# Experts' weights loaded as one contiguous piece per partition, with the normed rows and gated units stored in the matching order

## The chip, the cores and the metric

The kernel runs on one core of a Trainium2 chip. The metric is the device time of one launch in microseconds (us). Everything is float32. The engines are TensorE (PE, with its weight loads shown as PEld), VectorE (DVE), ScalarE (ACT), GpSimd (POOL) and SyncE (SP). Transfers between HBM and the on-chip memory (SBUF) are moved by 16 DMA engines, which share the work of queues that SP, ACT and POOL feed.

## The reference

One step of a small hybrid model on 640 tokens of width 1024 (512 "sample" tokens and 128 "prompt" tokens). A token-mixing part (retention, attention, a state space model, three gates, an output projection) is followed by a mixture of experts:

```
h2   = rms(x) * norm2_g * (1 + scale2) + shift2          # 640 x 1024
p    = softmax(h2 @ w_router + b_router)                 # 16 experts in 4 groups; best group, top 2 in it
hid  = silu(h2 @ w_gate[e]) * (h2 @ w_up[e])             # 1024 -> 512 for each chosen expert
x    = x + gate2 * sum_e weight[e] * (hid @ w_down[e])   # 512 -> 1024
y    = rms(x) * final_norm_g
```

Each expert has w_gate and w_up of 1024 x 512 and w_down of 512 x 1024, 2 MB each, so the 48 matrices of 16 experts are 100.7 MB. A matrix product over 1024 (or 512) inner columns is the same sum whatever order the inner columns are taken in, as long as both operands use one order.

## The kernel before, in words

The program is one hand-ordered stream of instructions for each engine, joined by semaphores. The part ahead of the experts (projections, retention, attention, merge) fills the first 845 us and is not touched.

**Output projection and routing (about 845 to 938 us).** The order on PE is written out in `OUT_STEPS` (L557): `project_out` of a 128-token tile in two halves, then `turn_rows` (eight 128x128 transposes of that tile's normed rows), `logits`, `rank`, and `pick`, which gathers the first expert's rows by a matmul. On DVE, `residual` adds the projection to x, `normed(t)` (L2231) makes tile t's normed rows NROWS with two instructions over 1024 columns (for the last tile, two instructions over each half of 512), and `choose_group`, `choose_first`, `choose_second`, `places` and `expert_order` do the routing. ACT sums squares ahead of `normed`. POOL stores the normed rows and scatters them to `scratch_x` (`spread`, L2836), one region of rows for each expert; `pos_out` counts the scatters.

**Experts (about 938 to 1251 us).** The tokens' choices are packed into 13 tiles of 128 rows: `MOE_GROUPS` is S Q S Q S Q S. An S tile belongs to one large expert. A Q is three tiles of 96 rows of their own expert plus 32 rows of a fourth expert shared by the three, so its matmuls are done in four column strips of 32 (L1133, 64 instructions in a unit), those of an S tile whole (L1129, 16 instructions in a unit). One unit (gate, up, or both halves of down) is 8 inner blocks of 128 by 512 columns, or 2 halves of 4 blocks. Block k multiplies the transposed rows COLS[:, :, k, :] with w[:, k, :]. For a tile, PE transposes the rows that POOL has fetched into ROWS2 (`slot_rows`, L1112), runs gate and up, transposes the gated units HID (`slot_turn`, L1150) and runs down. ACT takes the tanh of gate (L1662), DVE makes HID in two instructions (`slot_gate` L2442, `slot_up` L2448). Four matrices of a Q's gates come first, then four of its ups, then four of its downs; `MOE_STEPS` interleaves an S tile with the Q that follows.

**Weights.** SP loads the 48 matrices, numbered j = 0 to 47 in the order of use, into a ring of 7 homes of 2 MB (`load_weights` L1319, `home_free` L1330). Matrices 0 to 2 (the first S) are loaded before the routing is known; matrix 3 and later are chosen by the routing, so SP waits for `expert_order` (L1341), which ends at 938 us. From then on SP waits until the home of matrix j - 7 has been read by its last tile, then issues matrix j. Matrices 18 and 19 are the first that the second Q's gate needs, 33 and 34 those of the third Q. In each home, partition p holds rows p, p + 128, p + 256, ... of the matrix: each DMA is 128 x 8 rows of 2 KB (gate, up) or 128 x 4 rows of 4 KB (down):

```
sp.dma_start(home, src.rearrange("(k p) c -> p k c", p=P)).then_inc(slot_in[j % RING], 16)
```

**End (1251 to 1282 us).** The last tile's rows are spread back by PE, DVE adds the gathered rows, normalises, and SP stores.

`general_passes` is a loop for token counts that overflow the 13 tiles; it is in the program and does no work in this run.

Of the kernel before, what the change touches and what calls it, by code (L numbers as in the profile page):

```python
# [8 lines left out]
ALU = mybir.AluOpType  # L9
# [3 lines left out]
P = 128  # L13
D = 1024
KD = D // P
SAMPLE, PROMPT = 512, 128
T = SAMPLE + PROMPT
NT = T // P
# [28 lines left out]
def build(nc, a, STOP=99):  # L47
# [188 lines left out]
    X2 = Region(4 * T).take(NT, D)  # L236
    BCG1 = Region(4 * T + 5120).take(2, D)
    BCSH = Region(4 * T + 7680).take(2, D)
    BCSC = Region(4 * T + 10240).take(2, D)
# [16 lines left out]
    THB = PROW  # L256
# [10 lines left out]
    WR = r.take(KD, NE)  # L267
# [40 lines left out]
    HID = r.take(3, 512)  # L308
# [7 lines left out]
    RING = len(W_HOME)  # L316
    W_UP = [x.rearrange("p (k c) -> p k c", k=KD) for x in W_HOME]
    W_DOWN = [x.rearrange("p (k c) -> p k c", k=4) for x in W_HOME]
    WG, WU, WD = [W_UP[0], W_UP[3]], [W_UP[1], W_UP[4]], [W_DOWN[2], W_DOWN[5]]
    TH = THB[:, 0]  # L320
# [14 lines left out]
    banks = ctx.enter_context(nc.psum_tensor("banks", [P, 8, 512], F32))  # L335
# [50 lines left out]
    route_in, h2_ready, h2_out, zero_out = sem("router_inputs_in"), sem("normed_row_ready"), sem("normed_row_stored"), sem("slots_zeroed")  # L386
    routing, exp_ready, pos_out = sem("routing_stage"), sem("router_exponentials"), sem("rows_in_slots")

    slot_in = [sem(f"expert_weights_in{j}") for j in range(RING)]
    row_in = [sem(f"slot_rows_in{b}") for b in range(2)]  # L390
    row_t, col_d, col_a = sem("slot_rows_turned"), sem("slot_columns_by_vector"), sem("slot_columns_by_scalar")
    gu_full, gu_free, th_ready = sem("gate_or_up_full"), sem("gate_or_up_emptied"), sem("gate_tanh")
# [10 lines left out]
    gate_full, up_full, hid_ready, hid_step = sem("gate_full"), sem("up_full"), sem("hidden_ready"), sem("hidden_step")  # L403
# [10 lines left out]
    def engine_tools(eng, step):  # L414

        count = [0]

        def done(ins):
            count[0] += 1
            ins.then_inc(step, 1)
            eng.wait_ge(step, count[0])

        def going(ins):
            count[0] += 1
            ins.then_inc(step, 1)
        return done, going, lambda: count[0]
# [6 lines left out]
    def at_least(eng, s, n):  # L436

        if not isinstance(n, int) or n > 0:
            eng.wait_ge(s, n)
# [73 lines left out]
    blocks = [(w_ada, D, 512 * n, 512) for n in ADA_FIRST]  # L513
# [111 lines left out]
    def _(pe):  # L625
# [94 lines left out]
        def turn_x(t):  # L720
            pe.wait_ge(xn_ready, t + 1)
            for half in range(2):
                transposes(vec, [X[:, t, P * k:P * k + P] for k in range(4 * half, 4 * half + 4)])

        def begin(_):
            pe.wait_ge(rows_in, 80)
            out = vec.open(pe)
# [515 lines left out]
    def _(sp):  # L1243
# [52 lines left out]
        for t in range(NT):  # L1296
            src = a["x_sample"][0, P * t:P * (t + 1), :] if t < NS else a["x_prompt"][0]
# [4 lines left out]
        while n_loaded[0] < FIRST_LAST_BLOCK:  # L1302
            load_block()
        sp.wait_ge(gates_used, 5)
        sp.dma_start(WR, a["w_router"].rearrange("(k p) e -> p k e", p=P)).then_inc(route_in, 16)
        sp.dma_start(BR, a["b_router"].rearrange("(o e) -> o e", o=1).broadcast_to([P, NE])).then_inc(route_in, 16)
        sp.dma_start(KM, a["k_moe"]).then_inc(route_in, 16)
        load_block()
# [4 lines left out]
        def load_weights(j, e):  # L1313

            which = WEIGHTS[j][0]
            home = (W_DOWN if which == "down" else W_UP)[j % RING]
            src = a[weight_name[which]][0]
            src = src[0] if e is None else src[bass.ds(e, 1)].rearrange("o r c -> (o r) c")
            sp.dma_start(home, src.rearrange("(k p) c -> p k c", p=P)).then_inc(slot_in[j % RING], 16)  # L1319

        def home_free(j):

# [21 lines left out]

        def gate_up_in(n, m, e, b):
            at_least(sp, up_full, n - 1)
            sp.dma_start(WG[b], a["w_gate"][0][e].rearrange("(k p) c -> p k c", p=P)).then_inc(slot_in[3 * b], 16)
            sp.dma_start(WU[b], a["w_up"][0][e].rearrange("(k p) c -> p k c", p=P)).then_inc(slot_in[3 * b + 1], 16)

        def down_in(n, m, e, b):  # L1350
            sp.wait_ge(dn1, NTILES + n - 1)
            sp.dma_start(WD[b], a["w_down"][0][e].rearrange("(k p) c -> p k c", p=P)).then_inc(slot_in[3 * b + 2], 16)

        def sp_pass(r):
            if not isinstance(r, int):
# [378 lines left out]
    def _(dve):  # L1734
        vec = Bank(0, 4, full_d, free_d, LATE_ROWS)
        done, going, steps_so_far = engine_tools(dve, dve_step)
        V_ = nc.vector
        tt, ts, stt, cp = V_.tensor_tensor, V_.tensor_scalar, V_.scalar_tensor_tensor, V_.tensor_copy
# [342 lines left out]
        for t in range(NT):  # L2081
            src = vec.take(dve)
# [12 lines left out]
        for d, t in KV_ORDER:  # L2095
            src = vec.take(dve)
# [10 lines left out]
        for t in range(NT):  # L2107
# [5 lines left out]
            src = vec.take(dve)  # L2113
# [17 lines left out]
        src = vec.take(dve)  # L2131
        vec.give(cp(KTT[:, 0:512], src))
        src = vec.take(dve)
# [4 lines left out]
        for i in range(4 * NT):  # L2138
            t, b = i // 4, i % 4
            n = 5 if t < NS else 1  # L2140
# [35 lines left out]
        for n in range(2):  # L2176
            ns = slice(512 * n, 512 * n + 512)
            for branch in range(3):
                for t in range(NT):
                    dst, tg = MER[:, t, ns], TG[3 * n + branch][:, t, :]  # L2180
                    src = vec.take(dve)
# [38 lines left out]
        def root(t, sums):  # L2220

            mean, half, y, u = (small[:, b + t:b + t + 1] for b in (8, 32, 16, 24))
            done(ts(mean, sums, 1.0 / D, EPS, ALU.mult, ALU.add))
            done(ts(y.bitcast(I32), mean.bitcast(I32), -0.5, float(0x5f3759df), ALU.mult, ALU.add))
            done(ts(half, mean, -0.5, None, ALU.mult))
            for _ in range(3):
                done(ts(u, y, y, half, ALU.mult, ALU.mult))
                done(stt(y, u, 1.5, y, ALU.add, ALU.mult))
            return y

        def normed(t):  # L2231
            s, h = 0 if t < NS else 1, NROWS[:, t, :]
            dve.wait_ge(sq_ready, len(ROOT_PARTS) + t + 1)
            y = root(t, small[:, t:t + 1])
            if t == 0:
                dve.wait_ge(bc_in, 48)
            for cols in (slice(512, D), slice(0, 512)) if t == NT - 1 else (slice(0, D),):
                done(stt(h[:, cols], X2[:, t, cols], y, BCSC[:, s, cols], ALU.mult, ALU.mult))
                tt(h[:, cols], h[:, cols], BCSH[:, s, cols], ALU.add).then_inc(h2_ready, 1)

        def columns_in(t):
            src = vec.take(dve)
# [188 lines left out]
        def slot_columns(t):  # L2431
# [2 lines left out]
                dve.wait_ge(gu_full, unit_of["up", t - 4] + 1)  # L2434
            cp(COLS[:, t % 4, 0:4, :], banks[:, 0 if t else 6, :].rearrange("p (a b) -> p a b", a=4)).then_inc(col_d, 1)

        def slot_gate(t):
            n, u = nth["gate", t], unit_of["gate", t]
            dve.wait_ge(th_ready, n + 1)
            if t >= 3:  # L2440
                dve.wait_ge(hid_t, nth["turn", t - 3] + 1)
            stt(HID[:, t % 3, :], THB[:, n % 2, :], 1.0, banks[:, (2, 3, 7)[u % 3], :], ALU.add, ALU.mult).then_inc(gu_free, 1)  # L2442

        def slot_up(t):
            u = unit_of["up", t]
            dve.wait_ge(gu_free, u)
            dve.wait_ge(gu_full, u + 1)
            tt(HID[:, t % 3, :], HID[:, t % 3, :], banks[:, (2, 3, 7)[u % 3], :], ALU.mult).then_inc(gu_free, 1)  # L2448

        def slot_gain(t):  # L2450
            done(stt(GAIN, GAIN_P, PROMPT_ROW[:, t:t + 1], BCG2[:, 0, :], ALU.mult, ALU.add))
# [100 lines left out]
        def dve_expert(n, m, e, b, prev, nxt):  # L2552
            dve.wait_ge(th_ready, NTILES + n + 1)
            dve.wait_ge(hid_t, NTILES + n - 1)
            stt(HID[:, b, :], TH, 1.0, banks[:, 2, :], ALU.add, ALU.mult).then_inc(hid_step, 1)
            if nxt:
                columns_of(*nxt)
            dve.wait_ge(hid_step, n + 1)
            dve.wait_ge(up_full, n + 1)
            tt(HID[:, b, :], HID[:, b, :], banks[:, 3, :], ALU.mult).then_inc(hid_ready, 1)  # L2560
            if prev:
                rows_out(*prev)

# [41 lines left out]
        mean, y, u = (small[:, b:b + NT] for b in (8, 16, 24))  # L2605
# [369 lines left out]
```

## Time and profile before

| | us |
|---|---|
| median of 3 runs | 1283.51 (1283.16 to 1284.45) |
| profiled execution, its own time | 1284.14 |
| span of the profiled execution | 1282.40 |
| PE busy in the span | 1195.0 |
| DVE busy in the span | 546.9 |

The profile is of one execution. Its times count from the first instruction; the span leaves out 1.74 us of the execution's own time. A view by windows gives, for a stretch, how long each engine was busy, the granted TensorE clock (1.00 is 2.4 GHz, 0.50 is 1.2 GHz), the busy share of the 16 DMA engines (it can pass 1 a little) and what they moved in GB/s. A busy PE means that matmuls were in flight, not that it ran at its peak.

### The profile page before, as it was taken

The page shows a single profiled execution, that of the slowest core. Times are in us where ns is not written, and L with a number is a line of the kernel's source. Part 1 is how long each engine was busy: PE and PEld are TensorE (multiplying, and loading weights), DVE is VectorE, ACT ScalarE, POOL GpSimd, SP SyncE. Part 2 cuts the span into 40 slices and gives each one's busy share as a digit, 9 for nine tenths or more (in the row PEclk, how much of TensorE's full clock was granted, in tenths as well). Part 3 has the DMA queues.
Part 4 walks back from the last instruction along what each step waited for, and adds up shares of the span by engine and source line. Part 5 has one row for each costly group of instructions (what it writes and reads, how often), then busy time and mean ns, then how long its engine had stood idle before and what let it go on. Part 6 is the DMA issues. An engine that isn't in the chain of part 4 may idle for free. (4 is left out here: it accounts for less than half of the span.)

```text
span 1282.4 us, 15065 instructions
## 1 busy us (share of the span) xinstructions
PE 1195.0 (93%) x5900; PEld 584.1 (46%) x5900; DVE 546.9 (43%) x1255; ACT 217.6 (17%) x533; POOL 219.2 (17%) x329
## 2 busy tenths in 40 slices
PE   3989999999999999999999999999879989999993
PEld 2446554464856544544444444445643333333331
DVE  5585737839445413323212223344771321121246
ACT  3111021203353322222210100101100000000001
POOL 3029100010079430000000122420120000000030
PEclk9899998999999999999999999999889999999997
DMA  9432410140322090110212557661189999999982
GB/s 322 168 128 21 89 66 22 66 65 2 106 78 86 1 360 1 66 54 12 66 33 99 211 190 276 223 248 49 76 309 366 401 371 369 388 366 389 388 301 85
DMA packets 94158, 221.73 MB, mean 173 GB/s; under 512 B 7464, under 2 KB 9272, under 8 KB 93568
## 3 DMA queue, kind: packets, MB, share of 16 engines
q1 hardware_dynamic: 78000, 173.37, 37.7%
q0 software_dynamic: 14128, 41.01, 10.5%
q10 hardware_dynamic: 1952, 6.31, 1.2%
q8 instruction: 49, 0.80, 0.3%
q14 instruction: 29, 0.24, 0.1%
HBM read 190.19 MB, written 28.38 MB: 170 GB/s over the span
## 5 line engine op out<-in xcount | busy, mean ns | idle before, releaser
L886 PE MATMUL banks<-wring,HT 128*128 128x512 f32 x480 | 216.0, 597 | 0.0
L1133 PE MATMUL banks<-REG 128*32 128x512 f32 x1008 | 177.3, 596 | 1.8 <-DMA REG<-w_gate 1.8
L673 PE MATMUL banks<-wring,HT 128*128 128x512 f32 (+1 forms) x400 | 160.4, 561 | 0.5 <-ACT REG L1449 0.5
L1026 PE MATMUL banks<-wring,REG 128*128 128x512 f32 x320 | 139.4, 594 | 1.5 <-DVEq L433 1.5
L886 PEld LDWEIGHTS banks<-wring,HT 128*128 128x128 f32 x480 | 87.8, 191 | 95.4 <-issue 93.0
L673 PEld LDWEIGHTS banks<-wring,HT 128*128 128x128 f32 x400 | 76.7, 194 | 78.9 <-issue 75.8
L1026 PEld LDWEIGHTS banks<-wring,REG 128*128 128x128 f32 x320 | 60.1, 190 | 78.2 <-issue 76.2
L1133 PE MATMUL banks<-wring,REG 128*32 128x512 f32 x432 | 80.7, 622 | 3.6 <-DMA REG<-w_gate 3.6
L1133 PEld LDWEIGHTS banks<-REG 128*32 128x32 f32 x1008 | 47.3, 110 | 68.9 <-issue 66.9
L1048 PE MATMUL banks<-wring,REG 128*128 128x512 f32 x160 | 69.7, 593 | 0.0
L2145 DVE TENSOR_REDUCE REG<-banks 128x1 f32<-128x640 f32 (+1 forms) x40 | 26.8, 712 | 72.5 <-PE banks L967 72.5
L649 PE MATMUL banks<-ident,REG 128*128 128x128 f32 x250 | 37.9, 306 | 21.1 <-ACT REG L1419 7.7
L1133 PE MATMUL banks<-HT,REG 128*32 128x512 f32 x288 | 56.4, 593 | 0.0
L2151 DVE COPY REG<-banks 128x640 f32<-128x640 f32 (+1 forms) x40 | 26.9, 713 | 54.3 <-PE banks L977 54.3
L2442 DVE SCALAR_TENSOR_TENSOR REG<-HT,banks 128x512 f32<-128x512 f32 x13 | 8.9, 688 | 90.1 <-ACT HT L1662 89.9
L649 PEld LDWEIGHTS banks<-ident,REG 128*128 128x128 f32 x250 | 31.9, 157 | 33.1 <-ACT REG L1419 7.8
L1048 PEld LDWEIGHTS banks<-wring,REG 128*128 128x128 f32 x160 | 29.9, 190 | 35.4 <-issue 35.4
L1129 PE MATMUL banks<-REG 128*128 128x512 f32 x96 | 42.6, 596 | 1.4 <-ACT REG L1669 1.4
L1519 ACT ACTIVATE REG<-banks 128x512 f32<-128x512 f32 x30 | 17.8, 596 | 152.0 <-PE banks L886 152.0
L2469 DVE TENSOR_TENSOR REG<-banks,REG 128x512 f32<-128x512 f32 x24 | 16.6, 692 | 58.0 <-PE banks L1133 32.6
L752 PE MATMUL banks<-wring,HT 128*128 128x512 f32 x80 | 39.5, 652 | 1.4 <-DVE HT L1913 1.4
L1133 PEld LDWEIGHTS banks<-wring,REG 128*32 128x32 f32 x432 | 21.1, 114 | 38.0 <-issue 38.0
(406 smaller groups left out, 1512.4 us busy)
## 6 DMA issues: line engine op xcount, KB each, us to landing
wring<-w_in SPq DMA_DIRECT2D x11, 2048.0 KB, 7.7
REG<-w_down SPq DMA_DIRECT2D x10, 2048.0 KB, 18.1
REG<-w_gate SPq DMA_DIRECT2D x9, 2048.0 KB, 25.1
HT<-w_ada SPq DMA_DIRECT2D x8, 2048.0 KB, 8.1
REG<-w_up SPq DMA_DIRECT2D x8, 2048.0 KB, 20.0
wring<-w_up SPq DMA_DIRECT2D x7, 2048.0 KB, 16.0
scratch_x<-REG POOLq DMA_DIRECT2D x17, 512.0 KB, 10.4
wring<-w_gate SPq DMA_DIRECT2D x4, 2048.0 KB, 17.6
```

The source lines that it names most:

```text
L649: last = nc.tensor.transpose(out[:, P * j:P * j + P], src, ident[:])
L673: last = mm(out[:, 0:cols], HT[:, k, P * t:P * t + P], w[:, k, 0:cols], start=k == 0, stop=k == KD - 1)
L752: last = mm(outs[t], HT[:, k, P * t:P * t + P], w[:, k, :], start=k == 0, stop=k == KD - 1)
L886: last = mm(chan.bank(), HT[:, k, P * (i % NT):P * (i % NT) + P], gate[1][:, k, :], start=k == 0, stop=k == KD - 1)
L1026: last = mm(out, x[:, k, P * t:P * t + P], w[:, k, :], start=k == 0, stop=k == 3)
L1048: last = mm(out, MERT[:, k, P * t:P * t + P], out_w[n][1][:, k, :], start=k == 0, stop=k == KD - 1)
L1129: last = mm(out, columns(k), ws[0][:, k, cols], start=k == 0, stop=k == ks - 1)
L1133: last = mm(out[js, :], columns(k)[:, js], ws[j == 3][:, k, cols], start=k == 0, stop=k == ks - 1)
L1519: chan.give(A(TG[GATE_ORDER[i // NT]][:, i % NT, :], src, ACT.Tanh, scale=0.5))
L2145: V_.tensor_reduce(AMAX[:, half:half + 1], flat[:, 1024 * half:1024 * half + P * n], AX.X, ALU.max, negate=True).then_inc(s_max[half], 1)
L2151: cp(PT[half][:, 0:n, P * b:P * b + P], flat[:, 1024 * half:1024 * half + P * n].rearrange("p (c q) -> p c q", c=n)).then_inc(pt_ready[hal ...
L2469: done(tt(OUT[:, n % 2, ns], banks[:, 5 + half, :], GAIN[:, ns], ALU.mult))
```

## The change

Partition p of a home now holds neighbouring rows of the matrix: rows 8p to 8p + 7 of w_gate and w_up, rows 4p to 4p + 3 of w_down. In HBM these are 16 KB in one run, and in SBUF too, so that each of the 128 partitions of a DMA is one piece of 16 KB. The router's matrix is loaded in the same order (512 bytes for a partition in place of 8 times 64 bytes). Inner block k then holds rows k, 8 + k, 16 + k, ..., so the rows that are multiplied with it must be in that order: `normed` writes column 8c + k of the normed row to place 128k + c, reading x, scale and shift eight columns (32 bytes) apart, and `slot_gate` and `slot_up` write unit 4c + k to place 128k + c, reading the tanh (SBUF) and the gate and up results (PSUM) four columns (16 bytes) apart. What they write is contiguous in each block. The number of instructions on every engine stays the same. The general passes get the same edits.

```diff
-        sp.dma_start(WR, a["w_router"].rearrange("(k p) e -> p k e", p=P)).then_inc(route_in, 16)
+        sp.dma_start(WR, a["w_router"].rearrange("(p k) e -> p k e", p=P)).then_inc(route_in, 16)
...
-            sp.dma_start(home, src.rearrange("(k p) c -> p k c", p=P)).then_inc(slot_in[j % RING], 16)
+            sp.dma_start(home.rearrange("p k c -> p (k c)"), src.rearrange("(p k) c -> p (k c)", p=P)).then_inc(slot_in[j % RING], 16)
...
+        by_block = lambda v: v.rearrange("p (c k) -> p k c", k=KD)
...
-            for cols in (slice(512, D), slice(0, 512)) if t == NT - 1 else (slice(0, D),):
-                done(stt(h[:, cols], X2[:, t, cols], y, BCSC[:, s, cols], ALU.mult, ALU.mult))
-                tt(h[:, cols], h[:, cols], BCSH[:, s, cols], ALU.add).then_inc(h2_ready, 1)
+            h = h.rearrange("p (k c) -> p k c", k=KD)
+            for ks in (slice(4, KD), slice(0, 4)) if t == NT - 1 else (slice(0, KD),):
+                x, scale, shift = (by_block(v)[:, ks, :] for v in (X2[:, t, :], BCSC[:, s, :], BCSH[:, s, :]))
+                done(stt(h[:, ks, :], x, y, scale, ALU.mult, ALU.mult))
+                tt(h[:, ks, :], h[:, ks, :], shift, ALU.add).then_inc(h2_ready, 1)
...
+        hid_blocks = lambda v: v.rearrange("p (c k) -> p k c", k=4)
+        blocks = lambda v: v.rearrange("p (k c) -> p k c", k=4)
...
-            stt(HID[:, t % 3, :], THB[:, n % 2, :], 1.0, banks[:, (2, 3, 7)[u % 3], :], ALU.add, ALU.mult).then_inc(gu_free, 1)
+            stt(blocks(HID[:, t % 3, :]), hid_blocks(THB[:, n % 2, :]), 1.0, hid_blocks(banks[:, (2, 3, 7)[u % 3], :]), ALU.add,
+                ALU.mult).then_inc(gu_free, 1)
...
-            tt(HID[:, t % 3, :], HID[:, t % 3, :], banks[:, (2, 3, 7)[u % 3], :], ALU.mult).then_inc(gu_free, 1)
+            tt(blocks(HID[:, t % 3, :]), blocks(HID[:, t % 3, :]), hid_blocks(banks[:, (2, 3, 7)[u % 3], :]), ALU.mult).then_inc(gu_free, 1)
```

## Rows read from the trace of the kernel before

**Rows 1.** The page's first part: busy time, share of the span, instructions of each engine.
```profile
PE 1195.0 (93%) x5900; PEld 584.1 (46%) x5900; DVE 546.9 (43%) x1255; ACT 217.6 (17%) x533; POOL 219.2 (17%) x329
```
**Rows 2.** Windows: busy PE, PEld, DVE, ACT, POOL, granted clock, DMA share, GB/s.
```profile
900.00:950.00 50.00, 41.56 (x190) 28.95 (x189) 38.02 (x164) 4.49 (x9) 10.92 (x13) 0.90 0.45 166
950.00:1000.00 50.00, 43.13 (x305) 16.35 (x308) 14.90 (x39) 4.13 (x7) 4.41 (x9) 0.90 1.05 363
1050.00:1100.00 50.00, 44.87 (x324) 16.19 (x326) 8.29 (x12) 3.54 (x6) 1.57 (x3) 0.93 1.03 370
```
**Rows 3.** Waits of PE, 940 to 1260: total us, times, longest.
```profile
PE banks L1112 <- DMA REG<-scratch_x: 6.2, 2, 5.2
PE banks L1133 <- DMA REG<-w_gate: 5.4, 2, 3.6
PE banks L1150 <- DVE REG L2448: 0.9, 1, 0.9
```
**Rows 4.** PE in order of time around both waits for weights: start, us, what, idle before.
```profile
1054.63 0.74 PE L1169 MATMUL banks<-ident,REG 128*128 128x128 f32 x5 [0.83 <-DVE REG L2435]
1058.98 1.07 PE L1133 MATMUL banks<-wring,REG 128*32 128x512 f32 x3 [3.61 <-DMA REG<-w_gate]
...
1068.25 0.66 PE L1150 MATMUL banks<-ident,REG 128*128 128x128 f32 x4
...
1153.44 7.08 PE L1133 MATMUL banks<-REG 128*32 128x512 f32 x64 [1.76 <-DMA REG<-w_gate]
1160.44 0.66 PE L1150 MATMUL banks<-ident,REG 128*128 128x128 f32 x4
```
**Rows 5.** SP's waits, 938 to 1212; landing of L1319's issues at 1038, then 1136.
```profile
SPq L1319 <- PE banks L1133: 112.1, 14, 14.1
...
DMA to landing us min/median/max: 20.4/23.2/26.0
...
DMA to landing us min/median/max: 17.0/17.0/17.0
```
**Rows 6.** Windows as in Rows 2: ups in flight, then downs.
```profile
970.00:978.00 8.00, 7.31 (x25) 3.36 (x20) 2.58 (x3) 1.14 (x2) 0.00 (x0) 1.00 1.05 388
1002.00:1014.00 12.00, 12.00 (x116) 3.81 (x112) 5.08 (x16) 0.60 (x1) 0.00 (x0) 1.00 1.03 409
```
**Rows 7.** The page's third part: a queue's packets, MB, share of 16 engines.
```profile
q8 instruction: 49, 0.80, 0.3%
```
**Rows 8.** Groups of DVE by shape: busy us, mean ns, idle before.
```profile
L2238 DVE SCALAR_TENSOR_TENSOR REG<-REG,small 128x1024 f32<-128x1024 f32 x4 | 5.1, 1284 | 0.1
L2239 DVE TENSOR_TENSOR REG<-REG 128x1024 f32<-128x1024 f32 x4 | 4.9, 1225 | 0.1
L2239 DVE TENSOR_TENSOR REG<-REG 128x512 f32<-128x512 f32 x2 | 1.4, 692 | 0.1
L1757 DVE TENSOR_SCALAR REG<-REG 128x16 f32<-128x16 f32 x4 | 0.7, 175 | 0.1
L1925 DVE SCALAR_TENSOR_TENSOR REG<-REG 128x16 f32<-128x16 f32 x1 | 0.2, 167 | 0.0
L2278 DVE TENSOR_TENSOR REG<-REG 128x12 f32<-128x12 f32 x4 | 0.4, 175 | 1.6 <-ACT REG L1635 1.6
```
**Rows 9.** DVE and PE in order of time around the last two normed tiles.
```profile
898.20 1.22 DVE L2239 TENSOR_TENSOR REG<-REG 128x1024 f32<-128x1024 f32 x1
...
900.42 1.04 PE L649 MATMUL banks<-ident,REG 128*128 128x128 f32 x8
...
914.89 0.66 PE L649 MATMUL banks<-ident,REG 128*128 128x128 f32 x4 [3.07 <-DVE REG L2239]
```
**Rows 10.** First fetched rows at PE; landing of L1677's stores at 1121, 1128 and 1229.
```profile
957.34 1.97 PE L1112 MATMUL banks<-ident,REG 128*128 128x128 f32 x8 [5.19 <-DMA REG<-scratch_x]
...
DMA to landing us min/median/max: 7.2/7.2/7.2
...
DMA to landing us min/median/max: 7.7/7.7/7.7
...
DMA to landing us min/median/max: 2.6/2.6/2.6
```

More of the change, by code:

```diff
@@ L1346, in gate_up_in @@
             at_least(sp, up_full, n - 1)
-            sp.dma_start(WG[b], a["w_gate"][0][e].rearrange("(k p) c -> p k c", p=P)).then_inc(slot_in[3 * b], 16)
-            sp.dma_start(WU[b], a["w_up"][0][e].rearrange("(k p) c -> p k c", p=P)).then_inc(slot_in[3 * b + 1], 16)
+            sp.dma_start(WG[b].rearrange("p k c -> p (k c)"), a["w_gate"][0][e].rearrange("(p k) c -> p (k c)", p=P)).then_inc(slot_in[3 * b], 16)
+            sp.dma_start(WU[b].rearrange("p k c -> p (k c)"), a["w_up"][0][e].rearrange("(p k) c -> p (k c)", p=P)).then_inc(slot_in[3 * b + 1], 16)
         def down_in(n, m, e, b):
             sp.wait_ge(dn1, NTILES + n - 1)
-            sp.dma_start(WD[b], a["w_down"][0][e].rearrange("(k p) c -> p k c", p=P)).then_inc(slot_in[3 * b + 2], 16)
+            sp.dma_start(WD[b].rearrange("p k c -> p (k c)"), a["w_down"][0][e].rearrange("(p k) c -> p (k c)", p=P)).then_inc(slot_in[3 * b + 2], 16)
         def sp_pass(r):
@@ L2554, in dve_expert @@
             dve.wait_ge(hid_t, NTILES + n - 1)
-            stt(HID[:, b, :], TH, 1.0, banks[:, 2, :], ALU.add, ALU.mult).then_inc(hid_step, 1)
+            stt(blocks(HID[:, b, :]), hid_blocks(TH), 1.0, hid_blocks(banks[:, 2, :]), ALU.add, ALU.mult).then_inc(hid_step, 1)
             if nxt:
@@ L2559, in dve_expert @@
             dve.wait_ge(up_full, n + 1)
-            tt(HID[:, b, :], HID[:, b, :], banks[:, 3, :], ALU.mult).then_inc(hid_ready, 1)
+            tt(blocks(HID[:, b, :]), blocks(HID[:, b, :]), hid_blocks(banks[:, 3, :]), ALU.mult).then_inc(hid_ready, 1)
             if prev:
```

## The prediction

> **What bounds the kernel now.** I read the totals first: PE is busy for 93% of the span, DVE for 43% [rows 1]. PE's own work is the same after the change, so only its idle time and its slow-clock time can move, and only in the two stages that the diff touches. The windows come next [rows 2]: from 900 to 950 us PE is busy 41.56 of 50 with the DMA engines half idle, so that stage waits for DVE's routing chain; from 950 on the DMA engines are full (share 1.03 to 1.05), while PE loses 6.9 us in 950 to 1000 and 5.1 us in 1050 to 1100. The expert stage is therefore two nearly equal streams, PE's matmuls and the weights' transfers, and the question is which ends last at each place.
>
> PE's waits in that stage say it [rows 3]: 6.2 us for the first two fetched tiles of rows, 5.4 us for w_gate, 0.9 us for the last gated units. In order of time [rows 4] the weight waits are two: 3.61 us up to 1058.98 and 1.76 us up to 1153.44, each at the first gate of a Q. The first one costs more than itself. That unit runs from 1058.98 to the next transpose at 1068.25, 9.27 us, where the same 64 instructions after the second wait take 1153.44 to 1160.44, 7.00 us. The window around it has a mean clock of 0.93 [rows 2]: after idling 0.83 and 3.61 us, PE was granted the lower level (1.2 GHz) for a while. So the first wait is worth 3.61 + 2.27 us, the second 1.76, together 7.64 us.
>
> Why are these matrices late? Matrix 19 was issued at 1038 and landed 20.4 us later, matrix 34 at 1136 and landed after 17.0 [rows 5]. One matrix alone moves in about 5.4 us (below), so 12 to 15 us of each is other matrices ahead in the queue: it is the rate of the transfers, not the moment of issue. SP itself waits 112.1 us for homes that PE still reads [rows 5], so the stream can be caught up; it is never more than 7 homes ahead.
>
> **The change, part by part.** *The weight transfers.* Beside rows of 2 KB (ups) the engines move 388 GB/s, beside rows of 4 KB (downs) 409 [rows 6], both at full share. A matrix of 2,097,152 bytes takes 5.41 us and 5.13 us. No row shows pieces of 16 KB from HBM at this load. Bounds: at the low end the longer piece gives nothing (388; a loss is a rival below), and the nearest row, 4 KB, gives 409. The two rows also give an estimate beyond: per DMA engine a 2 KB row takes 84.5 ns and a 4 KB row 160.2 ns, so 75.7 ns for each 2 KB and 8.7 ns for each row; 16 KB then takes 614 ns, 427 GB/s or 4.92 us a matrix. I take that, as the only difference between the rows is the length of the piece, and give the sum at 409 beside it.
>
> The savings add up as long as the queue never runs dry, and at 1038 it had 15 us in it. Up to matrix 19, 17 matrices pass (3 to 19: 12 gates and ups, 5 downs): 12 x 0.49 + 5 x 0.21 = 6.9 us. Matrix 19 lands at 1052.1, before PE asks at 1055.37 (1054.63 + 0.74), so the wait goes, and with it the slow clock: after 1.76 us of idling at 1153 the unit kept full speed, and here 0.83 us is left. Up to matrix 34, 32 pass (22 and 10): 22 x 0.49 + 10 x 0.21 = 12.9 us, landing at 1140.5; PE, 5.9 us earlier, asks at 1145.8. That wait goes too. Homes don't undo this: matrix 34's home comes free with PE, 5.9 us earlier, near 1130, and 4.1 us of queue and 4.9 us of its own still end near 1139 to 1140. At 409 the numbers are 3.4 and 6.2 us: 0.2 us of the first wait and about 1.2 of the second stay, and the gain is 6.2 in place of 7.6.
>
> *The first fetched rows.* PE's 5.19 us before 957.34 [rows 10] hang on scatters and row loads that share the engines with the first three matrices. A 512 KB store took 2.6 us alone and 7.2 beside weights in 2 KB rows, 7.7 with a matrix of 4 KB rows among them [rows 10]: the wait of some 5 us is about that of one matrix, and hardly depends on the length of its rows. I take no change, within 1.5 us either way.
>
> *Normed rows.* Eight instructions over 1024 columns (1284 and 1225 ns) and four over 512 now read 32 bytes apart [rows 8]. Contiguous, DVE takes (1225 - 692) / 512 = 1.04 ns a column. The strided reads that the trace shows are short: 16 elements, one operand 32 bytes apart (L1925), 167 ns against 175 for 16 contiguous (L1757); 12 elements with both operands 16 bytes apart (L2278), 175. At half rate they would take 192 and about 184. I take nothing. The upper bound is half rate: +1.07 us for each long instruction, +0.53 for each short one. Tiles 0 to 2 would be hidden behind PE's projections. Tile 3 is ready at 899.42 and turned from 900.42 [rows 9], so 1.0 of its 2.13 us is hidden; tile 4's four instructions, for which PE already waits 3.07 us, would cost all of 2.13.
>
> *Gated units.* 26 instructions over 512 read SBUF and PSUM 16 bytes apart; no row shows such a PSUM read. PE waits for one of them only, the last [rows 3]; the others are covered by the next units' matmuls. At half rate: +0.53 us. Together the upper bound of the strides is 1.1 + 2.1 + 0.5 = 3.8 us. Here a rule of the Trainium skill speaks against the change: "Advanced Engine Details and Errata", section Memory Cachelines, says that SBUF reads want at least two hits in a line of 16 bytes, PSUM contiguous pairs of float32, and that a new line for each access pays. By that rule the strides cost and the rival below decides; the short rows disagree so far, and none is long enough to settle it.
>
> *The rest.* The router's matrix lands earlier, but is wanted only at the first logits, 50 us after its issue: nothing. SP issues fewer pieces; it was waiting for homes anyway.
>
> Sum: 1284.14 (the profiled execution's own time, 0.63 above the median) - 7.64 = 1276.5; against the median, 1283.51 - 7.64 = **1275.9, say 1276**.
>
> **The rivals.** *Strided reads run at half rate*: tile 3, tile 4 and the last tile cost 3.8 us, 1279.7. For it: the long instructions have no precedent. Against it: the short rows [rows 8]. This is what the skill's cacheline rule would do here.
>
> *The pieces are moved as before*, cut to 2 KB on the way or limited by something else than their count: no gain, 1283.5. Against it: 409 beside 388, and the instruction queue's packets average 0.80 MB / 49 = 16 KB [rows 7], so such packets exist.
>
> *Small transfers wait for pieces instead of bytes*: matrices 3 to 5 are then all in the engines ahead of the last scatter, 14.8 us in place of 5.4. The first rows come 9.4 us later and eat the gain: 1285. Against it: 7.7 beside 7.2. The Trainium skill ("DMA: Bandwidth & Descriptors", Queues, rings and completion order) has engines switch queues only after a whole packet of descriptors; by it longer descriptors lengthen this wait, and 7.7 beside 7.2 agrees only weakly.
>
> *Slower*: pieces of 16 KB move slower than the old mix, because each engine then reads from and writes to one partition's place for long. Break-even is the mean of the old mix, (30 x 5.41 + 15 x 5.13) / 45 = 5.32 us or 394 GB/s. At 370, 5.67 us a matrix, 32 matrices take 22 x 0.26 + 10 x 0.54 = 11.1 us longer up to the second wait, and PE waits for them: about 1295. No row excludes it; the step from 2 KB to 4 KB points the other way.
>
> **How the numbers follow.** Forecast (409 GB/s or more, strides free) 62%, near 1276 (1273.5 to 1278); half-rate strides 13%, 1279.7; no faster pieces 7%, 1283.5; small transfers late 8%, 1285; slower pieces 10%, 1290 and more. The measurement tells about 0.2%, 2.6 us: faster means under 1280.9. The first two cases are faster (75%); no faster pieces and most of the late transfers are the same (13%); slower is 12%. A range of 1273.5 to 1283 holds the first two and a part of the third.
>
> **What the profile after would show.** Right: windows of weights at 409 to 430 GB/s; no wait of PE for w_gate, or under 1.5 us; clock 1.00 in the second Q; L2238 and L2448 at their old durations. Wrong: L2238 near 2.3 us (strides); PE's wait for the first rows over 10 us (small transfers); weight windows under 394 GB/s with longer waits for w_gate (slower pieces).

## The result and the profile after

The change made the kernel slower: 1292.02 us (median of 4 runs, 1290.74 to 1292.75) against 1283.34 us for the kernel before on the same chip; ratio 1.0071, 95% interval 1.0058 to 1.0083. The prediction said 1276 us, range 1273.5 to 1283. The profiled execution after took 1291.89 us, its span 1290.1 us, 7.7 us more than the span before.

TensorE's and ScalarE's work is what it was [rows 1]; VectorE has 12.9 us more, and the weights' queue far fewer and larger packets (78,000 before). From the page's first and third parts:

```profile
PE 1196.2 (93%) x5900; PEld 585.0 (45%) x5900; DVE 559.8 (43%) x1255; ACT 217.5 (17%) x533; POOL 219.8 (17%) x329
...
q1 hardware_dynamic: 42288, 173.37, 35.9%
```

The windows of after answer to [rows 2]. The columns are as there: busy PE, PEld, DVE, ACT, POOL, granted clock, DMA share, GB/s.

```profile
880.00:900.00 20.00, 18.54 (x66) 11.76 (x67) 7.05 (x19) 1.75 (x3) 0.53 (x1) 0.83 0.07 27
...
900.00:950.00 50.00, 39.97 (x183) 28.47 (x182) 38.83 (x145) 3.90 (x8) 10.98 (x12) 0.86 0.36 137
950.00:1000.00 50.00, 33.78 (x174) 14.15 (x176) 18.97 (x61) 3.53 (x6) 4.64 (x9) 0.80 0.86 314
1050.00:1100.00 50.00, 48.48 (x301) 19.42 (x297) 10.80 (x14) 4.14 (x7) 2.57 (x5) 1.00 1.00 384
...
1020.00:1030.00 10.00, 10.00 (x96) 3.04 (x88) 5.08 (x16) 0.60 (x1) 0.00 (x0) 1.00 1.01 431
```

From 950 to 1000 PE is busy 9.4 us less than before, while from 1050 to 1100 it has gained 3.6 us and full clock. So the change gave something late and took more early. The last row answers to [rows 6]: the weights did move faster, 431 GB/s in a stretch with few other transfers.

The waits of PE in the two stages (total us, times, longest; the first two rows 845 to 945, the third 940 to 1260):

```profile
PE banks L649 <- DVE REG L2243: 5.9, 3, 3.8
...
PE banks L1065 <- issue: 1.6, 1, 1.6
...
PE banks L1112 <- DMA REG<-scratch_x: 15.5, 2, 10.5
```

The wait for w_gate [rows 3] is gone. The wait for the first fetched rows grew from 6.2 to 15.5 us, and there is a new one at the logits. PE in order of time (start, duration, what, idle before):

```profile
881.46 3.07 PE L1065 MATMUL banks<-REG 128*128 128x16 f32 x16 [1.65 <-issue]
884.37 1.95 PE L649 MATMUL banks<-ident,REG 128*128 128x128 f32 x8
886.11 8.38 PE L1048 MATMUL banks<-wring,REG 128*128 128x512 f32 x16
...
903.63 1.10 PE L649 MATMUL banks<-ident,REG 128*128 128x128 f32 x8 [0.49 <-DVE REG L2243]
...
918.93 0.66 PE L649 MATMUL banks<-ident,REG 128*128 128x128 f32 x4 [3.83 <-DVE REG L2243]
921.13 1.11 PE L649 MATMUL banks<-ident,REG 128*128 128x128 f32 x4 [1.54 <-DVE REG L2243]
...
943.62 7.10 PE L1129 MATMUL banks<-HT,REG 128*128 128x512 f32 x16 [2.08 <-DVE REG L2439]
...
968.11 1.97 PE L1112 MATMUL banks<-ident,REG 128*128 128x128 f32 x8 [10.52 <-DMA REG<-scratch_x]
975.09 1.97 PE L1112 MATMUL banks<-ident,REG 128*128 128x128 f32 x8 [5.02 <-DMA REG<-scratch_x]
...
1070.22 0.74 PE L1169 MATMUL banks<-ident,REG 128*128 128x128 f32 x5 [0.83 <-DVE REG L2439]
...
1077.89 0.66 PE L1150 MATMUL banks<-ident,REG 128*128 128x128 f32 x4
```

The same place in the trace of before, for the second logits, the turn and the projection behind them:

```profile
882.21 1.93 PE L1065 MATMUL banks<-REG 128*128 128x16 f32 x16
883.99 1.07 PE L649 MATMUL banks<-ident,REG 128*128 128x128 f32 x8
884.89 7.03 PE L1048 MATMUL banks<-wring,REG 128*128 128x512 f32 x16
```

The last two rows of after are those around the unit that stood at the first wait of [rows 4]. The unit follows its transposes at once, and 7.67 us pass from their start to its end; before it was 13.62 us (1054.63 to 1068.25).

VectorE's groups by shape (busy us, mean ns of one) answer to [rows 8]. L2242 and L2243 are the normed rows, L2449 and L2456 the gated units; the first row is the gated units' first instruction in the kernel before:

```profile
L2442 DVE SCALAR_TENSOR_TENSOR REG<-HT,banks 128x512 f32<-128x512 f32 x13 | 8.9, 688 | 90.1 <-ACT HT L1662 89.9
...
L2449 DVE SCALAR_TENSOR_TENSOR REG<-HT,banks 128x512 f32<-128x512 f32 x13 | 14.3, 1100 | 81.8 <-ACT HT L1662 81.6
L2456 DVE TENSOR_TENSOR REG<-REG,banks 128x512 f32<-128x512 f32 x13 | 8.9, 687 | 61.2 <-PE banks L1133 50.1 <-PE banks L1129 11.0
L2242 DVE SCALAR_TENSOR_TENSOR REG<-REG,small 128x1024 f32<-128x1024 f32 x4 | 8.3, 2083 | 0.1
L2243 DVE TENSOR_TENSOR REG<-REG 128x1024 f32<-128x1024 f32 x4 | 8.1, 2016 | 0.1
```

The long strided reads cost about 0.80 us more each (2083 for 1284, 2016 for 1225). L2449 reads the tanh in SBUF and the product in PSUM, both 16 bytes apart, and takes 1100 ns in place of 688. L2456 reads only PSUM with that step, and takes 687 as before. So the price is on SBUF (e6 below reads the tanh in order and the product with the step).

The small transfers (issue to landing, the median of twelve stores, then the minimum, median and maximum of the same stores; the last row is that of before):

```profile
scratch_out<-REG ACTq DMA_DIRECT2D x12, 512.0 KB, 11.3
...
DMA to landing us min/median/max: 2.6/11.3/14.1
...
DMA to landing us min/median/max: 2.6/7.2/9.6
```

A store that is alone still lands in 2.6 us; the median of the twelve, eleven of them beside weights, is 11.3 in place of 7.2.

**Where the 7.7 us are.** Three stretches separate the parts of the change. A: from the first logits (the start of the first group of 16 of L1065) to gate 0. B: from gate 0 to the turn of the second fetched tile (the second group of L1112). C: from there to the end of the span. For after, A = 943.62 - 870.17, B = 975.09 - 943.62, C = 1290.1 - 975.09; for before, the starts in its trace are 872.48, 938.17 and 960.30.

| us | A | B | C | median, ratio to before (95% interval) |
|---|---|---|---|---|
| before | 65.69 | 22.13 | 322.10 | |
| after | 73.45 | 31.47 | 315.01 | 1292.02, 1.0071 (1.0058 to 1.0083) |
| difference | +7.76 | +9.34 | -7.09 | |

The sum is +10.0 us; 2.3 us less stand in the span, because the profiled execution of after came to its first logits 2.31 us earlier. Over the fourteen traces of this study that moment lies between 870.16 and 872.48 us, and 2.1 of the 2.31 us were there 90 us earlier, ahead of anything that the change touches. So the end of one execution is uncertain by that much, and the stretches are compared instead.

### The profile page after: what moved, and what is told of

Its sections match the earlier page's. It is cut to its first block and busy times, and to the rows that moved or that the text cites. A ratio compares the mean times of both kernels' runs of the same rounds, so it can differ in the third digit from the quotient of the medians.

```text
span 1290.1 us, 15065 instructions
## 1 busy us (share of the span) xinstructions
PE 1196.2 (93%) x5900; PEld 585.0 (45%) x5900; DVE 559.8 (43%) x1255; ACT 217.5 (17%) x533; POOL 219.8 (17%) x329
## 5 line engine op out<-in xcount | busy, mean ns | idle before, releaser
L2449 DVE SCALAR_TENSOR_TENSOR REG<-HT,banks 128x512 f32<-128x512 f32 x13 | 14.3, 1100 | 81.8 <-ACT HT L1662 81.6
## 6 DMA issues: line engine op xcount, KB each, us to landing
wring<-w_gate SPq DMA_DIRECT2D x4, 2048.0 KB, 11.8
```

## The experiments

Theory T: three separate terms. Long pieces end the waits for w_gate (C), strided reads of SBUF by VectorE delay the routing stage (A), and long pieces keep back the small transfers that share the engines with them (B). Times of before in the ratios are those of the runs shared with each kernel. In e1 to e4, e8 and e10 to e12 one side of the inner order is left as it was, so the experts multiply columns by rows that don't belong together; the work is the same in kind and amount. (In e10 and e11 that holds for the router too, so those tokens may go to other experts; the tiles, the instructions and the bytes stay the same.)

**e1: strides alone** (the change with the old loads of `load_weights`):

```diff
-            sp.dma_start(home.rearrange("p k c -> p (k c)"), src.rearrange("(p k) c -> p (k c)", p=P))...
+            sp.dma_start(home, src.rearrange("(k p) c -> p k c", p=P))...
```

> The changed kernel with the weights loaded in the old order and rows of 2 KB (the router in the new order, so the routing is the same; the experts' inner order no longer fits, which this run leaves so). Theory T (three separate terms: strided SBUF reads, a wait of small transfers for one long piece each, a faster weight stream): only the strides act. The first gate starts about 5.5 us later than in the kernel before, the first fetched rows land as before (a 512 KB store in about 7.2 us), both waits for w_gate stay: about 1283.4 + 5.5 = 1289. Rival R1 (the late first rows come from the later, strided DVE chain): the first rows are late here too, PE's wait for them is about 15 us, 1295 to 1299.

**e2: pieces alone** (the kernel before with the change's line in `load_weights`).

> The kernel before with the experts' weights loaded as pieces of 16 KB, DVE and router untouched (the inner order of the experts no longer fits, left so). T: 1283.4 - 7.7 (no waits for w_gate, no slow clock there) + about 10 (PE's wait for the first two fetched tiles near 15 us in place of 6.2, and a longer slow clock after it) = about 1286; a 512 KB store beside weights takes about 11.4 us. R1: the first rows are on time, 1276. R2 (the wait of small transfers comes from how many matrices SP has queued, not from the length of a piece): as T here.

**e3 and e4: pieces of 8 KB and of 4 KB** (the kernel before, `cuts` pieces for a partition: 2, or 4; in e4 w_down keeps its 4 KB; the line is broken in two here):

```diff
+            sp.dma_start(home.rearrange("p (h k) c -> p h (k c)", h=cuts),
+                         src.rearrange("(h p k) c -> p h (k c)", h=cuts, p=P))...
```

> As e2 with two pieces of 8 KB for each partition of a matrix (inner order left unfitting). T: a small transfer of eight pieces for each DMA engine waits 0.49 us plus one weight piece (0.31 us) for each of its pieces: 2.6 + 8 x 0.80 = 9.0 us for a store; the weights move near 420 GB/s; about 1283.4 - 7.5 + 4.3 = 1280. R2: the store takes 11 us as with 16 KB and the time is that of e2.

> As e2 with pieces of 4 KB for all three matrices (w_down as in the kernel before; inner order of gate and up left unfitting). T: 2.6 + 8 x (0.49 + 0.16) = 7.8 us for a store; weights near 409 GB/s, so about 6.2 us of gain and 1 to 2 us of later first rows: about 1278.5. R2: depends on the queue; with 512 pieces for a matrix SP is held back again, so near T.

**e8: long pieces late** (the kernel before; matrices 0 to 8 in their old pieces, the rest in 16 KB):

```diff
+            if j < 9:
+                sp.dma_start(home, src.rearrange("(k p) c -> p k c", p=P))...
+            else:
+                sp.dma_start(home.rearrange("p k c -> p (k c)"), src.rearrange("(p k) c -> p (k c)", p=P))...
```

> The kernel before, with 16 KB pieces for the weights from the tenth matrix on alone; the nine that are in flight while the rows are sent, scattered and fetched keep 2 KB pieces (the inner order of the later experts doesn't fit then). T (the small transfers' wait comes from the length of the pieces that are in flight beside them): stores land in 2.6 to 10 us, the first fetched row waits 5 to 6 us as before, no wait on w_gate: 1276 us (1274.5 to 1278.5), the gain that was predicted for the weights alone. Rival R (long pieces cost wherever they are, or the gain needs the early ones too): 1281 us or more.

Measured, with the stretches from each profile as above:

| | A | B | C | median, ratio (95% interval) |
|---|---|---|---|---|
| before | 65.69 | 22.13 | 322.10 | |
| e1, strides alone | 73.54 | 22.27 | 321.97 | 1289.54, 1.0045 (1.0032 to 1.0059) |
| e2, pieces alone, 16 KB | 66.32 | 31.18 | 315.12 | 1284.79, 1.0004 (0.9991 to 1.0017) |
| e3, 8 KB | 66.10 | 26.37 | 314.66 | 1280.71, 0.9978 (0.9967 to 0.999) |
| e4, 4 KB | 66.09 | 23.12 | 314.49 | 1278.13, 0.9961 (0.9948 to 0.9974) |
| e8, 16 KB from matrix 9 | 66.39 | 22.20 | 314.55 | 1277.66, 0.9954 (0.9936 to 0.9972) |

The parts separate cleanly. The strides move A alone. Every longer piece takes 7.0 to 7.6 us from C, and 4 KB takes no less than 16 KB. In these five kernels B grows with the length of the pieces that are in flight there: 1.0 us at 4 KB, 4.2 at 8 KB, 9.1 at 16 KB, and 0.1 in e8, which has 16 KB pieces everywhere but in the matrices that are in flight while the first rows are scattered and fetched. That ends the rivals of e1 (late rows from the later VectorE chain: B is 22.27 there) and of e2 (the number of matrices that SP has queued: in e2, e3 and e4 alike it issues matrices 3 to 5 within 4 us and matrix 6 only behind the last row store, and B still differs). PE's wait in B for e2, e3, e4 and e8:

```profile
PE banks L1112 <- DMA REG<-scratch_x: 15.2, 2, 10.4
```
```profile
PE banks L1112 <- DMA REG<-scratch_x: 10.4, 2, 6.7
```
```profile
PE banks L1112 <- DMA REG<-scratch_x: 7.2, 2, 5.4
```
```profile
PE banks L1112 <- DMA REG<-scratch_x: 5.5, 2, 3.6
```

The stores show it by themselves. The issues of L1677 (L1678 in these two) in e3, then e4:

```profile
scratch_out<-REG ACTq DMA_DIRECT2D x12, 512.0 KB, 9.0
```
```profile
scratch_out<-REG ACTq DMA_DIRECT2D x12, 512.0 KB, 7.5
```

With 7.2 us before and 11.3 after, a 512 KB store beside weights goes up by 4.1 us when the pieces grow eightfold. A store is 128 rows of 4 KB, eight for each engine if they are shared evenly. By the estimate in the prediction a weight piece holds an engine for 0.085, 0.160 and 0.614 us at 2, 4 and 16 KB, and for 0.311 at 8 KB (4 x 75.7 + 8.7 ns). Eight times the growth over 2 KB is 0.6, 1.8 and 4.2 us, which over 7.2 gives 7.8, 9.0 and 11.4: measured are 7.5, 9.0 and 11.3. This is an estimate that fits, not a view of the engines' queue: it is as if one piece of the other queue went by for each row of the store. The Trainium skill says the like ("DMA: Bandwidth & Descriptors", Queues, rings and completion order): an engine serves its queues in turn and changes only after a whole packet. The landings agree with its direction; what a packet holds no run here shows.

**e10 and e11: which of the normed tiles cost** (the kernel before; the strided read in tiles 0 to 2 alone, or in tiles 3 and 4 alone; the lines are e11's, and e10 has the two orders the other way round); **e12: the gated units alone**, as in the change's diff:

```diff
+                order = "p (k c) -> p k c" if t < 3 else "p (c k) -> p k c"
+                x, scale, shift = (v.rearrange(order, k=KD)[:, ks, :] for v in (X2[:, t, :], BCSC[:, s, :], BCSH[:, s, :]))
```

> The kernel before with the strided read of the normed rows in tiles 0 to 2 alone (the weights don't fit these tiles then). T (the late tile 2 delays the columns and the logits of the tile before it on TensorE, and a slower clock follows the wait): a wait of about 1.6 us ahead of the second logits near 881, tile 3 turned near 904 in place of 900.4, gate 0 near 941.5, 1286 to 1287.5 us. Rival R (these tiles are hidden behind TensorE's projections, as was predicted): gate 0 near 938, 1283 to 1284 us, and all of the strides' 5.5 to 6.2 us in tiles 3 and 4.

> The kernel before with the strided read of the normed rows in tiles 3 and 4 alone (the weights don't fit these tiles then). T: tile 3 0.5 us late, tile 4's halves 0.8 each later, gate 0 2 to 3.2 us later, near 940.5, 1285.5 to 1286.5 us. Rival R (all of the strides' cost is here): gate 0 near 944, 1289 us or more.

> The kernel before with the gated units alone in the change's order, tanh and product read 16 bytes apart (w_down doesn't fit them then). T (the step ends while TensorE is in the up projection): the slot_gate instruction 1100 ns in place of 688, slot_up 687, TensorE's waits as before, 1283 to 1284 us. Rival R (the 0.41 us stand on the path in each of 13 tiles): 1287 to 1289 us, which would be most of the strides' price.

| | A | B | C | median, ratio (95% interval) |
|---|---|---|---|---|
| e10, tiles 0 to 2 | 68.90 | 21.95 | 321.70 | 1287.89, 1.0032 (1.0017 to 1.0048) |
| e11, tiles 3 and 4 | 68.16 | 22.08 | 320.76 | 1284.8, 1.0015 (1.0003 to 1.0027) |
| e12, gated units | 65.63 | 22.41 | 322.17 | 1283.13, 1.0003 (0.9993 to 1.0013) |

Tiles 0 to 2 cost at least about as much as tiles 3 and 4: 3.2 us of A against 2.5, and 0.32% against 0.15% of the time, where the intervals overlap. The gated units cost nothing that shows, although their first instruction is as slow as in after (1100 ns). The rival in which the early tiles were hidden falls. The times were 0.4 us above what T expected of e10 and 0.7 below what it expected of e11. In the ratios the three parts make 0.50% and e1 0.45%, so they account for it; in A they make 5.6 of e1's 7.9 us, and the rest is in PE's own instructions in that one execution of e1 (its second logits take 2.92 us, in e10 1.93). PE in e10, then in e11:

```profile
883.64 1.93 PE L1065 MATMUL banks<-REG 128*128 128x16 f32 x16 [1.65 <-issue]
885.42 1.64 PE L649 MATMUL banks<-ident,REG 128*128 128x128 f32 x8
886.85 8.19 PE L1048 MATMUL banks<-wring,REG 128*128 128x512 f32 x16
```
```profile
915.57 1.12 PE L649 MATMUL banks<-ident,REG 128*128 128x128 f32 x4 [3.84 <-DVE REG L2242]
917.75 1.11 PE L649 MATMUL banks<-ident,REG 128*128 128x128 f32 x4 [1.06 <-DVE REG L2242]
```

In e11 tile 4's halves wait 3.84 and 1.06 us, before 3.07 and 0.73: PE asked first and VectorE answers later. What is late in e10 isn't the normed tile itself but what is queued behind it on VectorE. In order of time there:

```profile
880.61 2.01 DVE L2241 TENSOR_TENSOR REG<-REG 128x1024 f32<-128x1024 f32 x1
882.53 0.17 DVE L2253 TENSOR_TENSOR REG<-banks,REG 128x16 f32<-128x16 f32 x1
882.85 0.69 DVE L2249 COPY REG<-banks 128x512 f32<-128x512 f32 x1
```

The copy (`columns_in`) holds the columns of the tile before, for the logits that PE does next; it ends at 883.54, and the logits start at 883.64. In the trace of before it ended at 882.10 and the logits started at 882.21 without a wait, the moment that PE was through with the projection ahead of them: the chain had no slack there. The copy in before:

```profile
881.41 0.69 DVE L2243 COPY REG<-banks 128x512 f32<-128x512 f32 x1
```

Behind the wait PE's instructions take longer (1.64 and 8.19 us, before 1.07 and 7.03), with a granted clock of 0.91 from 880 to 900 in e10, 0.83 in after, and 1.00 before. Not every wait is followed so, and not in every execution: behind 3.07 us of waiting tile 4's first half turned in 0.66 us in before, and behind 3.06 us in 1.11 in e2, which has no strides.

**e5: pairs of rows.** Gate and up in 4 KB pieces, w_down as it was (one row of 4 KB); the normed rows are stored even columns first, so that VectorE reads 8 bytes apart, and the gated units are left alone (`cuts` is 4; logits, gate and up take block `block_of(k)` of the columns in place of block k; the router's matrix is loaded in pairs of rows too):

```diff
+            sp.dma_start(home.rearrange("p (h k) c -> p h (k c)", h=cuts),
+                         src.rearrange("(h p k) c -> p h (k c)", h=cuts, p=P))...
...
+        odd_even = lambda v: v.rearrange("p (x k) -> p k x", k=2)
...
+        block_of = lambda k: 4 * (k % 2) + k // 2
```

> Gate and up weights in 4 KB pieces (two neighbouring rows), normed rows stored even columns first, so DVE reads them 8 bytes apart instead of 32; the gated units as before. T: below some step the read is free (the 128x1024 normed instructions stay near 1284 and 1225 ns), gate 0 starts near 938, the first fetched row waits about 6.5 us, no wait on w_gate: about 1278.5 us (1277 to 1280), as with 4 KB pieces alone (1278.1). Rival R (any step in SBUF costs what 32 bytes cost, 2083 and 2016 ns): the strides' price of 5.5 to 6.2 us comes back, 1283.5 to 1284.5 us.

Measured: 1276.66 us, ratio 0.9946 (0.9931 to 0.9962); A 65.61, B 23.10, C 314.04. T holds for its mechanism: the strided read at 8 bytes is free. The time is 0.3 us under the range that it gave. VectorE's groups for the normed rows in e5:

```profile
L2245 DVE SCALAR_TENSOR_TENSOR REG<-REG,small 128x1024 f32<-128x1024 f32 x4 | 5.1, 1284 | 0.1
L2246 DVE TENSOR_TENSOR REG<-REG 128x1024 f32<-128x1024 f32 x4 | 4.9, 1225 | 0.1
```

This version is faster than both kernels, and its gain of 6.7 us is near the 7.6 that were predicted for the weights.

**e9: e5 with two rows of w_down in a piece too**, the gated units in the order that fits (the expectation calls these pieces 4 KB; two rows of w_down are 8 KB):

> The version with 4 KB pieces for gate and up, and w_down in 4 KB pieces as well, the gated units stored even columns first (8-byte steps in DVE's reads). T: no wait on a weight is left on TensorE with 4 KB pieces of gate and up alone, so a still higher rate has nothing to end: 1276.7 us within 1.5, DVE's slot_gate and slot_up instructions at 687 to 688 ns, the first fetched row waiting 5.4 us. Rival R1 (the transfers still set the end somewhere): 1275 us or less. Rival R2 (longer down pieces hold up the small transfers again): the first row waits 6 us or more, 1278 us or more.

Measured: 1277.3 us, ratio 0.9954 (0.9936 to 0.9971); A 66.48, B 23.41, C 314.19. That can't be told from e5: no wait for a weight was left to end, as T said. The gated instructions took 687 ns each.

**e6: writes in place of reads.** The change, but VectorE reads the normed rows in order and writes them 512 bytes apart; ScalarE writes the tanh in blocks, reading PSUM 16 bytes apart:

```diff
+                tmp = in_rows(SQ2.rearrange("p a b -> p (a b)"))[:, :, ks]
+                done(stt(tmp, x, y, scale, ALU.mult, ALU.mult))
+                tt(h[:, :, ks], tmp, shift, ALU.add).then_inc(h2_ready, 1)
```

> The change with the same 16 KB pieces and the same inner order, but the normed rows are read in their own order and written 512 bytes apart, and the tanh is written in blocks by ScalarE, which reads PSUM 16 bytes apart, so that DVE reads SBUF in order. T (only DVE's reads of SBUF have a price): normed instructions near 1284 and 1225 ns, the slot_gate instruction 688 ns, ScalarE's tanh near 597 ns; gate 0 near 938, time as pieces alone, 1285 us (1284 to 1286.5). Rival R (a strided write costs as much as a strided read): 2083 and 2016 ns again and 1290 to 1293 us. Rival R2 (ScalarE pays for the strided read of PSUM): tanh 0.8 us or more, some 0.2 us for each of 13 tiles where the tanh ends last, 1286 to 1288 us.

Measured: 1288.44 us, ratio 1.0037 (1.0024 to 1.0049); A 69.35, B 31.07, C 314.91. Both T and R missed: the instruction that writes with a step costs 1940 ns in place of 1225, the one that reads and writes in order 1286, so A grows by 3.7 us, about half of the strides' price. ScalarE's tanh takes 597 ns as before, so R2 falls, and `slot_gate`, which now reads only PSUM with the step, takes 687 (last row).

```profile
L2244 DVE TENSOR_TENSOR REG<-REG 128x1024 f32<-128x1024 f32 x4 | 7.8, 1940 | 0.1
L2243 DVE SCALAR_TENSOR_TENSOR REG<-REG,small 128x1024 f32<-128x1024 f32 x4 | 5.1, 1286 | 0.1
...
L2451 DVE SCALAR_TENSOR_TENSOR REG<-HT,banks 128x512 f32<-128x512 f32 x13 | 8.9, 687 | 81.9 <-ACT HT L1662 81.7
```

**e7: TensorE takes the step.** The change's pieces, VectorE in order, and the transposes and `pick` read every eighth (fourth) column; the last tile's turn therefore waits for both halves of its normed row:

```diff
+        eighth = lambda v, k: v.rearrange("p (c k) -> p k c", k=KD)[:, k, :]
-                    last = mm(banks[:, 6 + k // 4, ...], NROWS[:, t, P * k:P * k + P], PICK[:, t, :],
+                    last = mm(banks[:, 6 + k // 4, ...], eighth(NROWS[:, t, :], k), PICK[:, t, :],
```

> The change with its 16 KB pieces, but no stride on DVE: TensorE's transposes and the pick read every eighth column of the rows (32 bytes apart) and every fourth of the gated units (16 bytes apart); the last tile's turn waits for both halves of its normed row. T (TensorE reads such columns at its usual pace): transposes 277 to 300 ns as before, 1285 us plus up to 1.5 for the last tile's half, 1285 to 1287 us. Rival R (TensorE pays the same factor of 1.8 as DVE): transposes above 400 ns, twelve more than 0.1 us in each of 13 tiles, 1300 us or more.

Measured: 1289.44 us, ratio 1.0056 (1.0036 to 1.0075); A 72.68, B 28.86, C 315.90. T missed in A. The transposes take 303 to 310 ns (277 to 300 before), but `pick` went from 7.67 and 3.84 us to 11.68 and 7.90, and stands ahead of gate 0. The weight loads (mean ns) show it; those of `pick` were 228 ns before, and those of the turned gated units, with columns 16 bytes apart, 140:

```profile
L1091 PEld LDWEIGHTS banks<-REG 128*128 128x128 f32 x80 | 19.3, 336 | 1.2 <-DVEq L2326 1.2
...
L1153 PEld LDWEIGHTS banks<-ident,REG 128*128 128x128 f32 x52 | 7.3, 209 | 11.8 <-issue 10.1 <-DVE REG L2451 1.7
```

## Why the prediction was wrong

**The weight transfers: right.** The sum took 7.64 us for the two waits and the slow unit; C lost 7.09 us, and 7.0 to 8.1 us in the other kernels with longer pieces but e7 (6.2, with strided transposes in C). The 2.27 us for the slow clock behind the first wait was right too: that window's clock is 1.00. The rate went as estimated only in stretches with few other transfers (431 GB/s against 427 forecast; 384 over 1050 to 1100), and the length beyond 4 KB bought nothing, since the waits were gone by then.

**"I take no change" for the first fetched rows: wrong, by 9.3 us.** This is the larger of the two steps that failed. The rival "small transfers wait for pieces instead of bytes", which had 8%, named the direction. That its price of 9.4 us meets B's 9.34 is luck. It let all three matrices go ahead of the last scatter and put the whole price there; POOL's wait for the scatters grew by 1.9 us only, and the rest came at the row loads, in two waits of PE (5.3 us more for the first tile, 4.0 for the second). POOL's first row load in before, then in after:

```profile
949.78 0.55 POOL L2863 DMA_DIRECT2D REG<-scratch_x  x1 [9.94 <-DMA scratch_x<-REG,sel]
...
957.14 0.55 POOL L2871 DMA_DIRECT2D REG<-scratch_x  x1 [11.84 <-DMA scratch_x<-REG,sel]
```

The rival was argued down by two stores, 7.7 us beside 7.2. The eleven stores beside weights in that trace land in 6.2 to 9.6 us, so two of them can show neither "hardly depends" nor a slope. And they differed by one doubling of one matrix's pieces, where the change made those of gate and up eight times as long; the median store then grew by 4.1 us, and by 0.3 at the first doubling (e4).

**"I take nothing" for the normed rows: wrong, by 7.8 us in A.** Three things failed in it. The rows that seemed to show free strides were 12 and 16 elements wide. At the price measured here, (2083 - 1284) / 1024 = 0.78 ns a column, 16 elements would differ by 12 ns; the step of 8 ns between 167 and 175 [rows 8] can't tell that from nothing. Second, "tiles 0 to 2 would be hidden behind PE's projections" counted only when the tile itself is wanted, not the copy queued behind it on VectorE; e10 shows 3.2 us there. Third, the upper bound of 3.2 us ahead of gate 0 held waits alone. PE's added waits in after are 1.65 + 0.49 + 0.76 + 0.81 = 3.7 us, in spite of a lower price than the bound took; another 3.4 us are PE's own instructions running longer behind the first of them (the second logits 3.07 for 1.93 us, the turn 1.95 for 1.07, the projection 8.38 for 7.03), with the granted clock at 0.83 in 880 to 900. `pick` took 0.6 us longer too (8.29 for 7.67), but it did so in e2 and e8 without strides (8.31 and 8.38); against e2, A is 7.1 us longer. The prediction gave a wait for weights its slow clock, and didn't give it to the waits that it was bounding. So the half-rate rival's 3.8 us was too small as well: in e1 the strides cost 0.45%, 5.8 us (A's 7.8 are those of one execution).

The cacheline rule of the Trainium skill ("Advanced Engine Details and Errata", Memory Cachelines), which the prediction set against the short rows, agrees with the measurements for SBUF: at 8 bytes, two float32 in a line of 16, the read is free (1284 ns), at 16 and 32 bytes it pays (1100 for 688, 2083 for 1284). For PSUM, where the same section wants pairs of float32 side by side, the measurement differs for these two engines: VectorE and ScalarE read it 16 bytes apart in 687 and 597 ns, as in order.

**Gated units: right for the time** (e12: no change), and the bound's 0.53 us was near the 0.41 that L2449 grew by.

**The chances: wrong in form.** The rivals were held against each other as if one at most would come, and each alone was smaller than, or near, the gain. Strides and late small transfers came together: 7.8 + 9.3 against 7.1. In the stretches strides alone and pieces alone add up to about the whole: +7.9 and +2.7 us against +10.0. In the ratios they come to 0.45% and 0.04% against 0.71%; with intervals of 0.12 to 0.14% to either side, whether the rest is more than chance is not settled. Two of the prediction's own signs of being wrong came: the normed rows' first instruction near 2.3 us (2.08), and PE's wait for the first rows over 10 us (15.5).

**Also late, and not seen in the time.** SP waited 14.6 us (1.6 before) for a store that landed late, in 18.0 us for 11.8, before it could load matrix 6. Then it waited 30.2 us for the home of matrix 2, which PE read late; the engines stood empty for a while, and PE still waited for no weight. The two waits (the second is the longest of seven), and a window of after:

```profile
SPq L1328 <- DMA scratch_h<-REG: 14.6, 1, 14.6
...
SPq L1319 <- PE banks L1129: 86.7, 7, 30.2
```
```profile
990.00:995.00 5.00, 5.00 (x18) 2.56 (x17) 1.22 (x2) 0.00 (x0) 0.00 (x0) 1.00 0.00 0
```

## What to carry to other kernels

Long pieces are good for the stream that is bound by transfers, up to where its waits end; beyond that they only hold back the small transfers that something waits for. Take the shortest piece that ends the wait (here 4 KB), or keep the pieces short while small transfers are in flight. When an instruction grows, look at what is queued behind it on its engine, and price each new wait of TensorE with the slower clock that can follow it. A short instruction can't show a price per column, and one pair of transfers can't show a slope.

## What the runs showed of the hardware that was not expected

- VectorE and ScalarE read PSUM 16 bytes apart at no cost (687 ns and 597 ns over 512 columns), while VectorE pays for the same step in SBUF (1100 ns for 688).
- VectorE also pays for writes: 512 bytes apart, 1940 ns for 1225 over 1024 columns.
- TensorE's weight loads of columns 32 bytes apart took 336 ns for 228 in `pick`, whose two parts lost 8.1 us by it; of columns 16 bytes apart 209 for 140 in the turns of the gated units, whose matmuls took 310 for 286.
- A 512 KB store beside weights landed in 7.2, 7.5, 9.0 and 11.3 us with pieces of 2, 4, 8 and 16 KB for gate and up; alone, in 2.6.
